# A two-layer hybrid backbone step: the short convolution summed in PSUM between the blocks of the input projection, its norms and gates there too, biases fetched as rows, residual norms with a square root

## What was changed

- **Convolution.** DVE multiplies a piece of z by the weights of its previous and its next row first (`neighbours`, two products into `conv_t`, which has four places); POOL then scales z in place; PE adds three matmuls in one PSUM bank: prev x first product, next x second product, identity x z (`convolve`). ACT copies the tile back to z, with SiLU for the pieces of group B (`convolved`). 30 matmuls of 384 columns in place of 20; DVE's 40 operations of the stage become 20.
- **Place.** Pieces 0 to 3 (group B) are convolved after block 3 of the projection, 4 to 7 after block 5, and 8 and 9 after `ckvT`. The third and fourth `ada(l, 1)` parts both follow block 3. The latent squares are taken after block 1, their Ln and Exp after block 2; the gates and the q/k norms (`gates`) follow block 3's convolutions on ACT and DVE.
- **Order behind.** `ada(l, 2)` moves from before `cqT` to behind `qpe`; its turn and `decay` move behind `kT`. Tanh and Sigmoid of the RWKV columns come after `qT`, and PE waits for them at `wdT` (`lora_z`).
- **Residual norms.** ACT takes Sqrt(ss / D + eps) directly and DVE the reciprocal; `root_table` puts one Sqrt ahead of the wait for x. Before norm 2, each group's square waits for its own half alone.
- **Start.** `ada_b` and the norm weights are fetched as 24 and 2 x 4 rows of 512, and PE turns them (`biasT`, 4 transposes) ahead of the first `ada_part`.

```diff
 def chunk_parts(l, c):
-    return [(l, 1, c - 1)] if 1 <= c <= 4 else []
+    return [(l, 1, q) for q in {1: [0], 2: [1], 3: [2, 3]}.get(c, [])]
+def chunk_convs(c):
+    return CONVS[0:4] if c == 3 else []
...
-            act.dma_start(sm["adabT"].rearrange("p (m k) -> p m k", k=4),
-                          a["ada_b"].rearrange("l (m p k) -> p (l m) k", p=128, k=4)).then_inc(adab_in, 16)
+            act.dma_start(bias_rows[0:24, :], a["ada_b"].rearrange("l (m n) -> (l m) n", n=512)).then_inc(adab_in, 16)
...
+                    b = tile(l, ("biasT",))
+                    for k in range(4):
+                        last = pe.transpose(b[:, 32 * k:32 * k + 32], bias_rows.rearrange("r (p k) -> r k p", k=4)[:, k, :],
+                                            cst("ident", 32)[:, 0:32])
...
+                def convolve(g, c):
+                    n = CONVS.index((g, c))
+                    b = tile(l, ("conv", g, c))[:, 0:CONV]
+                    pe.wait_ge(z_mid, l * 10 + n + 1)
+                    mm(b, cst("prev"), conv_t[n % 4][0], True, False)
+                    mm(b, cst("next"), conv_t[n % 4][1], False, False)
+                    mm(b, ident, z[:, g, SHIFTED[c]:SHIFTED[c] + CONV], False, True).then_inc(filled, 1)
...
                 def norm(which, n):
                     for g in range(2):
+                        if which:
+                            act.wait_ge(empty["V"], tiles.emptied(l, ("out", 1, g)))
...
-                        act.nop().then_inc(ss_ready, 1)
-                    act.wait_ge(ss_eps, n)
-                    act.activation(sm["rs"][:, 0:2], sm["ss"][:, 2:4], ACT.Ln)
-                    act.drain()
-                    act.activation(sm["rs"][:, 2:4], sm["rs"][:, 0:2], ACT.Exp, scale=-0.5).then_inc(rs_ready, 1)
+                    act.activation(sm["rs"][:, 0:2], sm["ss"][:, 0:2], ACT.Sqrt, bias=sm["eps"], scale=1.0 / D
+                                   ).then_inc(rs_ready, 1)
...
+                def gates():
+                    act.drain()
+                    act.nop().then_inc(silu_done, 1)
+                    for g in range(2):
+                        act.activation(z[:, g, Z_GATE:Z_GATE + 256], z[:, g, Z_GATE:Z_GATE + 256], ACT.Silu)
+                    act.activation(beta, z[:, :, Z_AB + 8:Z_AB + 16].rearrange("p g (d h) -> p d g h", d=2), ACT.Sigmoid)
+                    act.wait_ge(gates_v, l * 4 + 1)
+                    act.activation(sm["nalog"], small["a_log"], ACT.Exp)
+                    act.activation(sm["t16"], sm["t16"], ACT.Exp)
+                    act.drain()
+                    act.activation(sm["t16"], sm["t16"], ACT.Ln, bias=1.0).then_inc(gates_a, 1)
+                    act.wait_ge(gates_v, l * 4 + 2)
+                    act.activation(sm["nqk"], sm["nqk"], ACT.Ln)
+                    act.drain()
+                    act.activation(sm["nqk"], sm["nqk"], ACT.Exp, scale=-0.5).then_inc(gates_a, 1)
+                    act.wait_ge(ckv_ready, l * 3 + 3)
...
+                def neighbours(n):
+                    g, c = CONVS[n]
+                    zc = z[:, g, SHIFTED[c]:SHIFTED[c] + CONV]
+                    if n >= 4:
+                        dve.wait_ge(filled, tiles.filled(l, ("conv",) + CONVS[n - 4]))
+                    tt(conv_t[n % 4][0], zc, mix3[:, 0, CONV * c:CONV * c + CONV], ALU.mult)
+                    tt(conv_t[n % 4][1], zc, mix3[:, 1, CONV * c:CONV * c + CONV], ALU.mult).then_inc(conv_in, 1)
```

More of the change, by code:

```diff
@@ L811, in _ @@
                             turning = (la, j)
[L813 to L830, removed]
+                    if l == 0 and c == 2:
+                        pe.wait_ge(const_in, 16)
+                    for q in chunk_convs(c):
+                        convolve(*q)
+                for q in CONVS[4:8]:
+                    convolve(*q)
                 for g in range(2):
@@ L860, in _ @@
                     last.then_inc(filled, 1)
+                for q in range(4):
+                    ada_part(l, 2, q)
                 for g in range(2):
@@ L873, in _ @@
                     last.then_inc(filled, 1)
+                turn_ada(l, 2)
+                b = tile(l, ("decay",))
+                pe.wait_ge(gates_v, l * 4 + 3)
+                for d in range(2):
+                    gd = gg[:, d, :, :]
+                    mm(b[:, 8 * d:8 * d + 8], cst(f"tri{d}"), gd, True, True)
+                    last = mm(b[:, 16 + 8 * d:24 + 8 * d], cst(f"strict{1 - d}"), gd, True, True)
+                last.then_inc(filled, 1)
                 for blk in range(3):
@@ L1403, in _, with root_table @@
                            ).then_inc(cT_ready, 1)
+            def root_table():
+                act.activation(sm["root"], sm["eps"], ACT.Sqrt)
             for l in range(LAYERS):
                 now[0] = l
+                root_table()
                 act.wait_ge(x_done, l + 1)
@@ L1506, in _ @@
+                    if c == 3:
+                        gates()
+                for q in CONVS[4:8]:
+                    convolved(*q)
                 for g in range(2):
@@ L1683, in _ @@
                              name)
-                act.wait_ge(empty["V"], tiles.emptied(l, ("out", 1, 1)))
+                root_table()
                 norm(1, l * 2 + 2)
@@ L1957, in _ @@
                 dve.nop().then_inc(gates_v, 1)
-                name = ("decay",)
-                dve.tensor_scalar(sm["ngc"], f(l, name)[:, 0:16], -1.0, None, ALU.mult)
-                done(dve.tensor_copy(sm["gcs"], f(l, name)[:, 0:32]), name)
-                take_ada(l, 2)
+                take_ada(l, 1)
+                dve.wait_ge(empty["A"], tiles.emptied(l, ("z", 4, 1)))
+                for n in range(4, 8):
+                    neighbours(n)
+                dve.wait_ge(empty["A"], tiles.emptied(l, ("z", 5, 1)))
+                for n in range(8, 10):
+                    neighbours(n)
                 for g in range(2):
```

229 lines of the change are left out of this document (120 added, 109 removed).

## What the kernel has to compute

```
h = rmsnorm(x) * (1 + scale1) + shift1      # scale, shift, gate: SiLU(c) @ ada_w + ada_b, 6 x 1024 each layer
z = h @ w_in                                # 1024 x 2896
  A: latent attention, q and kv through low-rank parts of z with an rmsnorm each, rotary keys
  B: gated delta rule; q, k, v = silu(short_conv(z, 3 taps)), q and k normalised per head of 64
  C: RWKV-7; its 1152 columns go through token_shift
x = x + gate1 * (concat(A, B, C) @ w_out)
h = rmsnorm(x) * (1 + scale2) + shift2
x = x + gate2 * MoE(h)                      # 64 experts, top 8, and a shared one
final: rmsnorm(x) * norm_f

short_conv: out[t] = z[t-1] * w[0] + z[t] * w[1] + z[t+1] * w[2]
token_shift: z + mu_prev * (z[t-1] - z) + mu_next * (z[t+1] - z)
```

## Where the time went without the edit

| | |
|---|---|
| time, median of 3 (all) | 2104.05 us (2103.68 to 2104.08) |
| the profiled execution's own time | 2103.88 us |
| its span | 2102.1 us |
| PE, DVE, ACT, POOL busy | 1853.3, 734.3, 569.8, 303.9 us |
| granted TensorE clock, mean | 0.94 |
| start of the projection, layers 0 and 1 | 47.74 and 1090.50 us |
| chain that ended last: PE, DVE, ACT | 81%, 9%, 3% |

### Profiler output for the unedited kernel

The page is one execution under the profiler, slowest core; times in us unless marked ns, Lnnn a source line. Parts: engine busy times, 40 slices in busy tenths (PEclk is TensorE's granted clock), DMA queues, the critical chain, the costliest instruction groups (busy, mean ns, idle before and its releaser), DMA issues.

```text
span 2102.1 us, 36737 instructions
## 1 busy us (share of the span) xinstructions
PE 1853.3 (88%) x14666; PEld 1039.9 (49%) x14666; DVE 734.3 (35%) x1450; ACT 569.8 (27%) x1170; POOL 303.9 (14%) x372
## 2 busy tenths in 40 slices
PE   3986877778999999999859778888799999999994
PEld 1444676744445444444324357776454454444451
DVE  0033467623422222222220435664423222222222
ACT  1023353422222222222220245533212222222222
POOL 0010132206810000000000102250277000000000
PEclk9998998989999999999979987889799999999997
DMA  8844210044999999999556530001469999999990
GB/s 314 330 155 165 104 67 4 14 179 180 388 386 370 386 382 377 376 381 375 231 208 248 192 109 9 5 2 69 160 268 382 381 377 379 378 385 374 384 366 32
DMA packets 97129, 518.67 MB, mean 247 GB/s; under 512 B 16256, under 2 KB 22016, under 8 KB 40064
## 3 DMA queue, kind: packets, MB, share of 16 engines
q1 hardware_dynamic: 81024, 505.64, 61.7%
q10 hardware_dynamic: 16000, 11.55, 1.8%
HBM read 515.27 MB, written 1.90 MB: 246 GB/s over the span
## 4 chain that ended last, share of the span: by engine, by line
PE 81%; DVE 9%; ACT 3%; issue 2%; ACTq 2%; DVEq 2%; DMA 0%; PEldq 0%; PEld 0%
PE P L1261 21%; PE P L726 20%; PE P L1297 11%; PE P L1243 9%; PE P L1309 8%; PE P L923 5%; DVE PR L1809 3%; DVE W L1809 2%; PE P L752 1%; ACTq L1397 1%; PE P L1281 1%; DVE z L1809 1%; DVE ring L1809 1%; PE P L1226 1%; PE P L1273 1%
## 5 line engine op out<-in xcount | busy, mean ns | idle before, releaser
L1261 PE MATMUL P<-ring,PR 128*64 128x512 f32 x2080 | 457.6, 592 | 2.1 <-DVE PR L2335 1.4
L1261 PEld LDWEIGHTS P<-ring,PR 128*64 128x64 f32 x2080 | 151.4, 137 | 295.3 <-issue 295.3
L726 PE MATMUL P<-ring,hT 128*128 128x512 f32 (+2 forms) x640 | 262.9, 575 | 19.9 <-ACT PR L1696 9.1
L1809 DVE TENSOR_TENSOR PR<-P,PR 128x512 f32<-128x512 f32 (+2 forms) x176 | 107.5, 651 | 402.1 <-ACT PR L1731 375.5
L1297 PE MATMUL P<-W,z 128*64 128x512 f32 x1040 | 237.5, 598 | 2.3 <-ACT z L1722 2.3
L726 PEld LDWEIGHTS P<-ring,hT 128*128 128x128 f32 x640 | 124.1, 207 | 156.7 <-issue 136.6
L1243 PE MATMUL P<-z,PR 128*128 128x128 bf16 x2080 | 178.2, 219 | 0.1
L1731 ACT ACTIVATE PR<-P 128x512 bf16<-128x512 f32 x130 | 70.5, 594 | 366.1 <-PE P L1297 366.1
L1309 PE MATMUL P<-PR,z 128*128 128x512 bf16 x520 | 157.9, 386 | 10.5 <-DVE z L1809 10.5
L1243 PEld LDWEIGHTS P<-z,PR 128*128 128x128 bf16 x2080 | 135.5, 98 | 52.4 <-issue 52.4
L1243 PE MATMUL P<-z 128*128 128x128 bf16 x1040 | 143.0, 219 | 0.0
(11 more groups left out here) (371 smaller groups left out, 2311.3 us busy)
## 6 DMA issues: line engine op xcount, KB each, us to landing
ring<-in_moe_w_gu SPq DMA_DIRECT2D x130, 2048.0 KB, 10.4
W<-in_moe_w_down SPq DMA_DIRECT2D x130, 1024.0 KB, 8.5
ring<-in_ada_w SPq DMA_DIRECT2D x24, 2048.0 KB, 10.5
ring<-in_w_in SPq DMA_DIRECT2D x20, 1024.0 KB, 7.9
ring<-in_w_out SPq DMA_DIRECT2D x4, 2048.0 KB, 8.6
ring<-in_shared_w_gu SPq DMA_DIRECT2D x2, 2048.0 KB, 9.5
ring<-in_w_in SPq DMA_DIRECT2D x4, 672.0 KB, 5.5
PR<-in_gdn_conv ACTq DMA_DIRECT2D x6, 384.0 KB, 12.6
```

The costliest lines, as they stand in the source:

```text
L726: return pe.matmul(out, lhsT, rhs, start=start, stop=stop)
L1261: last = pe.matmul(P[64 * s:64 * s + 64, gb, :], xe[i][:, k, 64 * s:64 * s + 64], v3(ring[s0 + s][:, :], KD)[:, k, :], start=k == 0, stop= ...
L1809: return dve.tensor_tensor(out, p, q, op)
```

## Forecast, written ahead of the run

TensorE was taken to bound the expert loops and projection, leaving its waits at the start, mixing stage and norms to save. From 2103.9 us, minus 10 (start), 18 (mixing) and 12 (norms): 2064, range 2055 to 2080.

## Timing with the edit

Faster: a run takes 2.2% less time than it did.

| | before | after |
|---|---|---|
| time, median of 4 (all) | 2104.07 us (2103.68 to 2107.4) | 2059.18 us (2056.11 to 2061.84) |
| ratio, 95% interval | | 0.9779 [0.9765, 0.9794] |
| span; own time of the profiled execution | 2102.1; 2103.88 us | 2057.4; 2059.22 us |
| granted clock, mean | 0.940 | 0.941 |

The forecast was 2064, in a range of 2055 to 2080. The sign and the size were right; 4.8 us are missing from the sum. The stretches after, in the columns of the earlier trace rows: the first is most of the projection with four convolutions in it, the second runs from the last block to the last `v` tile, the third is a piece of the expert loop (3335 of PE's 3362 records are in the trace, so its 477.78 is a little low).

What follows compares the result with a forecast made beforehand.

Steps and rivals of the forecast that it cites:

- The bound: Expert loops and projection are TensorE's; time can be saved at the start, the mixing stage (twice) and the norms.
- rival 4: Expert loops lose pace as pairs wait for weights; at 1 us a pair, 2129 us; chance 2%.
- The start, 10: Before the projection: row loads issue quickly, projection starts at 36.5 us; gain 10 us, bounds 4 and 12.
- Rival 2: At the start, weights keep DMA full and ada parts run at half clock; gain only 4, 2070 us; chance 15%.
- The mixing stage, 9.0 a layer, 18: Behind the projection: waits and half clock go, matmuls are added; 9.0 us gained per layer, bounds 11.9 and 3.
- The four waits: PE in the mixing stage: DVE between shifts, before first ada part, gates before decay, rotated q; 13.3 us per layer removed.
- rival 1: Mixing-stage convolutions wait for DVE, POOL and late ACT; 7 us per layer lost, 2078 us; chance 14%.
- 1.6 us for small gaps: Mixing stage, per layer: bank and semaphore gaps and one more half-clock stretch cost 1.6 us, bounds 0 and 5.
- the last block to the last `v` at about 55: Layer 1's mixing stage: this stretch falls from 71.8 us, less 8 for pieces lying earlier, to about 55.
- The table load, 1.3: Before attention: an Exp table load behind the wait for the maximum costs 1.28 us, 0 if taken early.
- The norms, 12: Residual norms: second norms gain twice 3.8, layer 1's first 2.6, final 1.8; sum 12 us, bounds 9 and 12.5.
- loops of the same length: Sign expected in the expert loops: their stretches keep their length; a changed length would show the forecast wrong.

Runs made afterwards that it cites:

- e5: Changed kernel with convolution pieces 0 to 3 moved behind the last projection block, the gates behind them: 2085.82 us, ratio 0.9912 to the kernel before.
- e4: The changed kernel unaltered, run and profiled again: 2056.69 us, ratio 0.9775 to the kernel before.
- e10: The changed kernel unaltered, run once more in the third group: 2054.37 us, ratio 0.9764 to the kernel before.
- e6: Changed kernel plus one dummy Exp on ACT behind the last sigmoid gate, loading the attention's table there: 2051.31 us, ratio 0.9753 to the kernel before.
- e11: Changed kernel plus the dummy Exp and two ada(l, 2) parts moved before the last two convolutions: 2034.89 us, ratio 0.9672 to the kernel before.
- e12: Changed kernel plus dummy Exp, split ada(l, 2) and 64 idle PE instructions at layer 1's head: 2038.62 us, ratio 0.9689 to the kernel before.
- e9: Kernel before plus 105 idle PE semaphore-look instructions, at the start and at layer 1's head: 2098.28 us, ratio 0.9977.
- e7: Changed kernel with two of four ada(l, 2) parts moved in front of the last two convolutions: 2036.22 us, ratio 0.9684 to the kernel before.
- e1: Kernel before with the start alone changed, biases and norm weights fetched as rows and turned by PE: 2099.4 us, ratio 0.9972.

## Looking back

### Why the prediction was right, and where it was not

- *The bound.* PE and its waits at three places: confirmed. The loops kept their pace (0.8 us of difference in the first, none in the second), so rival 4 fell.
- *The start, 10.* Measured 10.5: the projection began at 35.60 (forecast 36.5), the first block took 29.35 in place of 27.70. The mechanism held to the end: the last wait is for w_in, whose first block lands at 35.47, behind the constants at 30.05. The bias transposes ran at 12.08, not before 11.7: they waited for the norm rows. Rival 2 fell.
- *The mixing stage, 9.0 a layer, 18.* In layer 0 the stage gave 13.6, less 2.3 behind it in the attention, 11.3: near my good bound of 11.9. The four waits went, and no new one came: rival 1 fell, but e5 shows how near it was, since its mechanism costs 12.2 us of PE a layer as soon as pieces 0 to 3 come too late. I had the cover right (block 4 and 5 over ACT's gates) and the 1.6 us for small gaps too high. The sign "the last block to the last `v` at about 55" came as 50.2. From the end of the first projection block to the attention PE's busy time fell from 109.64 to 109.15 us although 6.7 us of matmuls were added, so the clock gave 7.2 back and not 5.3. With 13.3 of waits gone this makes the 13.9 us by which the stretch got shorter (130.96 to 117.05), and leaves nothing for gaps. In layer 1 the stage gave 8.0 in this profile, since the last ada part and the turns behind it ran at half clock and the waits for the weights were 8.7 us; the same kernel's other profiles give 10.4 (e4) and 13.8 (e10).
- *What I left out.* The recurrences took back 7.4 us in layer 0, attention's 2.3 in it, mostly by a lower clock (0.84 against 0.90 in the stretch above, where executions of one kernel lie up to 3.3 us apart); my table of stretches had no row for them. Of the forecast's 18, 15.9 came in the stages from the projection to w_out, over both layers.
- *The table load, 1.3.* Right in kind and place. From the attention's first matmuls to the second transpose behind them PE took 4.24 us before and 7.08 after in layer 0, 6.54 in layer 1: 2.3 to 2.8 us more. e6 shows 1.28 of it as PE's wait; the rest are matmuls at half clock behind it, which e11 and e12 have without the load. The Trainium skill ("ScalarE: Activation LUTs", "What ACT_TABLE_LOAD costs") would have had 2.66. The trace doesn't agree: no drain of 1.38 us stands beside this load (it ends at 183.56 + 1.28 = 184.84, and the exponential starts at 184.85), and the wait shrank by 1.28 when it went.
- *The norms, 12.* In the stages' table about 11.5: 4.6 and 2.3 for the second norms with what surrounds them, 2.3 each for the head of layer 1 and the final norm (after taking off the exits). In the second norm DVE's scaling starts 1.79 us after the last square began:

```profile
434.32 1.06 ACT L1446 ACTIVATE PR<-x 128x1024 f32<-128x1024 f32 x1 [5.72 <-DVE x L1851]
435.29 0.19 ACT L1446 ACTIVATION_READ_ACCUMULATOR PR<-x 128x1 f32 x1
435.54 0.30 ACT L1449 ACTIVATE small<-small 128x2 f32<-128x2 f32 x1
```
```profile
436.11 1.42 DVE L1875 TENSOR_SCALAR PR<-x,small 128x1024 f32<-128x1024 f32 x2
```

  The final norm waits for its weights as forecast, 0.40 us:

```profile
2051.77 2.48 DVE L2478 SCALAR_TENSOR_TENSOR PR<-x,small,W 128x1024 f32<-128x1024 f32 x2 [0.40 <-DMA W<-in_norm_f]
```

- *The missing 5 us.* The step that was wrong is "loops of the same length": the loops were, their exits were not. 4.2 us at the first and 3.5 at the second, 7.7 together, went with the short branches that e9 gets by the place of PE's code alone, and no term had them. As kernel time e9 shows 4.9 of its own 7.5, so 7.7 is what the two profiles say and not a measured share of the gain. Against the forecast's 40 the parts are: start +0.5, projection to w_out -2.1, norms -0.6, loop -0.8, exits +7.7, together 4.7 us more. Within the second, the mixing stage of layer 0 was better than forecast and the recurrences behind it worse: the forecast hit partly because things that it didn't know had opposite signs. That part is luck.
- *The bounds.* Two don't follow from their own terms. The bad bounds of the mixing stage (no clock back, 3 for the convolutions, 1.3, 5) add up to 2.7 us slower per layer, not 3 faster; and the range's slow end takes 10 for the start, where its own bad bound is 4. The range held because none of these came.

### What to carry to other kernels

Read the wait's whole chain before moving a block of work: what hangs on it, not its own PE time, decides its place (e5). A stall that is "kept" is the next thing to remove: splitting a four-part load so that the first two parts free their ring slots early gave more than the load switch and the norms together (e7). When one edit shifts the time by less than about 5 us in such a kernel, look at the granted clock and at the sequencer's branches before crediting it, and profile the same kernel more than once: here single stages of one program differed by up to 6 us between profiles.

### What the runs showed of the hardware that I had not expected

- A branch of PE behind a loop took 0.18 to 0.45 us or 2.0 to 3.9 over all profiles. Where the code lay decided it for one branch at each exit (3.41 and 3.24 us became 0.45 and 0.36); the other four changed by 0.42 us at most. 105 idle instructions took 4.9 us off the kernel.
- The same 2510 matmul records took 148.9 to 155.1 us of the stretch at a granted clock of 0.90 to 0.84, with nothing in it changed; 151.0 to 154.3 in three executions of one program.
- SP, with weight pieces and the constants outstanding, spent long in issuing the next ones (the row includes 1.97 us of waiting for a ring slot):

```profile
16.37 12.94 SPq L600 DMA_DIRECT2D ring<-in_w_in  x4
```

  The third of the four took 7.20 us by itself and ended at 26.86, 0.07 behind the landing of the fourth ada piece at 26.79. In e4 and e1, with 7.82 and 7.97 us, it ended 0.14 behind that landing. So an issue can hold its queue until an earlier transfer lands; that it waits for exactly this one is not shown.
